# Selecting the experts of the first head from the first tile alone, and moving the next two heads' key matching into the first unit, in a fused mixer and expert-retrieval block

**Profile.** How to read it: one execution, slowest core, us unless ns; L and a number is a source line. 1 busy time by engine, 2 the same in 40 slices (tenths; PEclk the granted TensorE clock), 3 DMA queues, 4 the chain that set the end, 5 groups by cost and what they waited for, 6 DMA issues and landing times.

```text
span 3182.4 us, 24433 instructions
## 1 busy us (share of the span) xinstructions
PE 2822.3 (89%) x7566; PEld 1350.6 (42%) x7566; DVE 2287.0 (72%) x5635; ACT 587.4 (18%) x1125; POOL 1317.3 (41%) x1074
## 2 busy tenths in 40 slices
PE   8999899989999999899898999997777777777777
PEld 6777444434444444444344444433232322233222
DVE  1455476777688888887776777777777777777775
ACT  3321211131133233111112111111111111111110
POOL 3324143343344344433433344444444444444442
PEclk9999899999999999999999999999999999999999
DMA  4214599999999999999999999999999999999996
GB/s 149 80 61 146 214 421 421 403 418 410 400 385 419 419 413 415 419 417 400 417 357 415 415 412 421 413 405 421 422 421 421 422 421 422 411 417 414 422 414 283
DMA packets 189459, 1191.67 MB, mean 374 GB/s; under 512 B 20360, under 2 KB 29840, under 8 KB 56080
## 3 DMA queue, kind: packets, MB, share of 16 engines
q0 software_dynamic: 147456, 1073.81, 81.7%
q1 hardware_dynamic: 41872, 116.30, 9.8%
HBM read 1169.05 MB, written 20.98 MB: 374 GB/s over the span
## 4 chain that ended last, share of the span: by engine, by line
PE 52%; DMA 26%; DVE 14%; issue 5%; POOL 2%; ACT 1%; DVEq 0%; SPq 0%; ACTq 0%; POOLq 0%
PE banks L1197 28%; DMA row<-in_experts,index 25%; PE banks L867 6%; PE banks L1099 5%; DVE row L1807 3%; POOL row L818 2%; PE banks L924 2%; PE banks L926 2%; PE banks L925 2%; PE banks L1111 2%; PE banks L1121 2%; DVE diag L1688 1%; PE banks L1094 1%; DMA late_gates<-late_gates 1%; PE banks L880 1%
## 5 line engine op out<-in xcount | busy, mean ns | idle before, releaser
L1197 PE MATMUL banks<-row,diag 128*128 128x512 f32 x4096 | 1892.3, 614 | 325.3 <-DVE diag L1688 325.2
L818 POOL DMA_INDIRECT row<-in_experts,index x1024 | 1205.0, 1177 | 1623.2 <-PE banks L1197 1502.2
L1807 DVE CUSTOM_DVE_ANT_0 row<-row,hcur 128x1024 f32<-128x1024 f32 x1024 | 1232.8, 1224 | 544.5 <-DMA row<-in_experts,index 518.2
L1197 PEld LDWEIGHTS banks<-row,diag 128*128 128x128 f32 x4096 | 777.7, 195 | 1399.4 <-issue 867.2
L1425 ACT ACTIVATE gelu<-dots 128x2 f32<-128x2 f32 x512 | 104.2, 203 | 2073.6 <-DVE dots L1807 2073.2
L1688 DVE TENSOR_SCALAR diag<-params,gelu,gate 128x128 f32<-128x128 f32 x1024 | 307.2, 344 | 1.8 <-ACT gelu L1425 1.5
L867 PE MATMUL banks<-h2T,wq 128*128 128x512 f32 x512 | 225.2, 598 | 1.1 <-ACT h2T L1258 1.1
L799 POOL TENSOR_TENSOR w_low<-stage,w_high 128x1024 fp32r<-128x1024 f32 x46 | 112.1, 2437 | 207.9 <-ACT w_high L1251 207.9
L1099 PE MATMUL banks<-late_hT,late_stage 128*128 128x512 f32 x400 | 175.8, 592 | 0.1
L867 PEld LDWEIGHTS banks<-h2T,wq 128*128 128x128 f32 x512 | 98.2, 192 | 124.7 <-issue 123.2
L1425 ACT ACT_TABLE_LOAD x101 | 129.6, 1283 | 1.8
(11 more groups left out here) (239 smaller groups left out, 1899.0 us busy)
## 6 DMA issues: line engine op xcount, KB each, us to landing
stage<-in_weights SPq DMA_DIRECT2D x38, 512.0 KB, 3.5
late_stage<-in_weights SPq DMA_DIRECT2D x38, 512.0 KB, 7.8
wq<-in_w_query SPq DMA_DIRECT2D x16, 1024.0 KB, 8.9
row<-in_experts,index POOLq DMA_INDIRECT x1024, 17.1
stage<-in_w_out SPq DMA_DIRECT2D x8, 512.0 KB, 3.8
xt<-merged_branches SPq DMA_DIRECT2D x8, 512.0 KB, 12.5
hcur<-h SPq DMA_DIRECT2D x8, 512.0 KB, 8.7
late_x<-in_x SPq DMA_DIRECT2D x8, 512.0 KB, 30.9
```

The lines of the kernel that those rows point to most:

```text
L818: pool.indirect_dma_start(out=rows[s], out_offset=None, in_=experts_in, in_offset=bass.IndirectOffsetOnAxis(ap=mem.index[:, i % INDEXES, k ...
L1197: last = pe.matmul(y[i // PH % 2][:, c, :], mem.diag[:, n % DIAGS, :], rows[SLOT_OF[n]][:, D + c * GROUP:D + (c + 1) * GROUP], start=False ...
L1807: last = dve.tensor_tensor_reduce(out=u, in0=u, in1=hcur[:, t % 2, :], scale=1.0, scalar=0.0, op0=ALU.mult, op1=ALU.add, accum_out=mem.dot ...
```

**Starting point.**

- time, median of 3 runs: 3185.64 us (3183.54 to 3187.08)
- the profiled execution: 3184.24 us, span 3182.4 us
- busy: TensorE matmul / VectorE / ScalarE / GpSimd: 89% / 72% / 18% / 41%
- gathers of rows: 1024, 1073.81 MB of 1191.67 MB moved, 81.7% of 16 DMA engines' span
- 400 to 440 us: DMA share, GB/s, TensorE busy: 1.01, 421, 36.48 us
- 600 to 1400 us: DMA share, GB/s, TensorE busy: 1.01, 412, 766.91 us
- 1900 to 3180 us: DMA share, GB/s, TensorE busy: 0.99, 410, 1023.00 us
- chain that ended last: PE 52%, DMA 26%, DVE 14%, issue 5%

**Task.**

```python
def peer_ffn(x, w_q, keys_1, keys_2, u_tab, v_tab):
    q = (x @ w_q).reshape(B, S, PEER_HEADS, PEER_KEY_DIM)            # 8 heads, 256 wide
    s1 = jnp.einsum('bshd,nd->bshn', q[..., :PEER_HALF], keys_1)     # 128 keys
    s2 = jnp.einsum('bshd,nd->bshn', q[..., PEER_HALF:], keys_2)
    v1, i1 = lax.top_k(s1, PEER_TOPK)                                # 16 of each
    v2, i2 = lax.top_k(s2, PEER_TOPK)
    cand_s = (v1[..., :, None] + v2[..., None, :]).reshape(...)      # 256 sums
    top_s, pos = lax.top_k(cand_s, PEER_TOPK)
    idx = ...                                                        # expert numbers, of 16384
    gate = jax.nn.softmax(top_s, axis=-1)
    # for each token, head and one of 16 experts: two rows of 1024 floats
    act = jax.nn.gelu(jnp.einsum('thkd,td->thk', u_tab[idx], x)) * gate
    return jnp.einsum('thk,thkd->td', act, v_tab[idx])

x = x + merged @ w_out
x = x + peer_ffn(rmsnorm(x, ffn_norm_w), ...)
return rmsnorm(x, final_norm_w)
```

**Patch.** The first tile's query for head 0 is computed alone behind the turning of tile 0 (16 matmuls of 128 columns), copied by ScalarE, matched behind the turning of tile 1 and copied to `mem.scores`, from where VectorE selects for unit 0. Head 0 is then asked and matched in full as before, and head 1 asked; head 1's match, head 2's query products and head 2's match now stand in unit 0: the first two ahead of rows 4 to 7, the last ahead of rows 12 to 15. VectorE selects for units 1 and 2 within unit 0 (behind dot products 11 and on), where it had selected for unit 2 alone; the store of head 1's scores moves to the first unit, too.

```diff
--- before.py
+++ after.py
@@ -380,6 +380,7 @@
         h2_turned = mem.banks[:, BANKS + 2:, :].rearrange("p b c -> p (b c)").rearrange("p (k m) -> p k m", k=KO)
         match = mem.banks[:, BANKS + 2:, :].rearrange("p b c -> p (b c)").rearrange("p (t c) -> p t c", t=GT)
         FINAL = EARLY - 1
+        first_match = bank[:, (N_OUT + GT) % BANKS, 0:2 * NKEYS]
 
 
         late_bank = [mem.banks[:, BANKS + n, :] for n in range(BANKS)]
@@ -471,6 +472,10 @@
         x3_ready = sem("x3_ready")
         out_stored = sem("out_stored")
 
+        first_query_done = sem("first_query_done")
+        first_query_taken = sem("first_query_taken")
+        first_match_done = sem("first_match_done")
+        first_scores_ready = sem("first_scores_ready")
         mixw_in = sem("mixw_in")
         ffnw_again_in = sem("ffnw_again_in")
         late_x_in = [sem(f"late_x_in{t}") for t in range(GT)]
@@ -637,7 +642,6 @@
                 sp.dma_start(hcur[:, 0, :], h2_out[0]).then_inc(hcur_in[0], 16)
                 store_scores(0)
                 load_wq(3)
-                store_scores(1)
 
             def load_x(t):
                 sp.dma_start(x[:, t, :], x_in[t]).then_inc(x_loaded[t], 16)
@@ -762,6 +766,8 @@
                     late(i * PLACES + p)
                     if p > 0:
                         continue
+                    if i == 0:
+                        store_scores(1)
                     head = route_head(i)
                     if head is not None:
                         if head < PH:
@@ -1059,12 +1065,37 @@
 
             for g in range(EARLY):
                 group(g, g == FINAL)
-            for t in range(GT):
-                turn_h2(t)
-            for head in range(LEAD):
-                ask(2 * head)
-                ask(2 * head + 1)
-                match_keys(head)
+            def ask_first():
+
+                pe.wait_ge(h2T_ready, 1)
+                pe.wait_ge(wq_in[0], 16)
+                for c in range(2):
+                    for k in range(KO):
+                        last = pe.matmul(query[:, c, 0:P], wq[:, 0, k, c * P:(c + 1) * P], h2T[:, k, 0:P],
+                                         start=(k == 0), stop=(k == KO - 1))
+                    last.then_inc(first_query_done, 1)
+
+            def match_first():
+
+                pe.wait_ge(keys_in, 16)
+                pe.wait_ge(dve_taken, x2_taken(0, 0))
+                for c in range(2):
+                    pe.wait_ge(first_query_taken, c + 1)
+                    last = pe.matmul(first_match[:, c * NKEYS:(c + 1) * NKEYS], qhT[:, c, 0:P],
+                                     keys[:, c * NKEYS:(c + 1) * NKEYS], start=True, stop=True)
+                last.then_inc(first_match_done, 1)
+
+            turn_h2(0)
+            ask_first()
+            turn_h2(1)
+            match_first()
+            turn_h2(2)
+            turn_h2(3)
+            ask(0)
+            ask(1)
+            match_keys(0)
+            ask(2)
+            ask(3)
 
             def block_of(c, shape, **dims):
 
@@ -1203,13 +1234,21 @@
             for i in range(UNITS):
                 t, h = divmod(i, PH)
                 if h == 0:
+                    if t == 0:
+                        pe.wait_ge(first_scores_ready, 1)
                     begin(t)
                 for p in range(PLACES):
                     late(i * PLACES + p)
-                    if route_head(i) is not None and p == 0:
+                    if i == 0 and p == 1:
+                        match_keys(1)
+                        ask(4)
+                        ask(5)
+                    if i == 0 and p == 3:
+                        match_keys(2)
+                    if i > 0 and route_head(i) is not None and p == 0:
                         ask(2 * route_head(i))
                         ask(2 * route_head(i) + 1)
-                    if route_head(i) is not None and p == 1:
+                    if i > 0 and route_head(i) is not None and p == 1:
                         match_keys(route_head(i))
                     add_rows(i, range(2 * p * BATCH, 2 * (p + 1) * BATCH))
 
@@ -1260,6 +1299,8 @@
             def take_query(q):
 
                 act.wait_ge(query_done, q + 1)
+                if q < 2:
+                    act.wait_ge(first_match_done, 1)
                 if q >= 2:
                     act.wait_ge(match_done, (q - 2) // 2 + 1)
                 if q == 2 * PH:
@@ -1339,16 +1380,22 @@
                     high(g, chunk_number(OUT_ROUND, 0) + c + 2)
                 norm_x2(g, 0)
                 norm_x2(g, 1)
-                for t in range(GT):
-                    take_h2T(t)
-                    if t + 2 < GT:
-                        norm_x2(g, t + 2)
-                for head in range(LEAD):
-                    take_query(2 * head)
-                    take_query(2 * head + 1)
-                    take_match(head)
-                for head in range(LEAD):
-                    numerators(head)
+                take_h2T(0)
+                norm_x2(g, 2)
+                for c in range(2):
+                    act.wait_ge(first_query_done, c + 1)
+                    act.activation(qhT[:, c, 0:P], query[:, c, 0:P], ACT.Copy).then_inc(first_query_taken, 1)
+                take_h2T(1)
+                act.wait_ge(first_match_done, 1)
+                act.activation(mem.scores[:, 0], first_match.rearrange("p (c n) -> p c n", c=2), ACT.Copy).then_inc(
+                    first_scores_ready, 1)
+                norm_x2(g, 3)
+                take_h2T(2)
+                take_h2T(3)
+                numerators(0)
+                take_query(0)
+                take_query(1)
+                take_match(0)
 
             for g in range(EARLY):
                 group(g, g == FINAL)
@@ -1440,11 +1487,22 @@
                     chain.restart()
                 for b in range(BATCHES):
                     gelus(i, range(b, b + 1))
-                    if route_head(i) is not None and b == 1:
+                    if i == 0 and b < 2:
+                        take_query(2 + b)
+                    if i == 0 and b == 3:
+                        take_match(1)
+                    if i == 0 and b == 4:
+                        take_query(4)
+                    if i == 0 and b == 5:
+                        take_query(5)
+                        numerators(1)
+                    if i == 0 and b == 6:
+                        take_match(2)
+                    if i > 0 and route_head(i) is not None and b == 1:
                         take_query(2 * route_head(i))
-                    if route_head(i) is not None and b == 3:
+                    if i > 0 and route_head(i) is not None and b == 3:
                         take_query(2 * route_head(i) + 1)
-                    if route_head(i) is not None and b == 4:
+                    if i > 0 and route_head(i) is not None and b == 4:
                         take_match(route_head(i))
                     if h == 0 and t > 0 and b == 3:
                         finish(t - 1)
@@ -1522,6 +1580,9 @@
                 if i >= GT * PH:
                     dve.wait_ge(match_taken, head_of(i) + 1)
                     sets = [mem.late_scores[i % PH][:, i // PH % GT, c * NKEYS:(c + 1) * NKEYS] for c in range(2)]
+                elif i == 0:
+                    dve.wait_ge(first_scores_ready, 1)
+                    sets = [mem.scores[:, 0, c, :] for c in range(2)]
                 elif direct(i):
                     dve.wait_ge(match_taken, head_of(i) + 1)
                     sets = [key_scores[:, 0, c * NKEYS:(c + 1) * NKEYS] for c in range(2)]
@@ -1668,11 +1729,10 @@
                 for t in range(GT):
                     norm_x2(g, t)
                 dve.wait_ge(iota_in, 16)
-                for head in range(LEAD):
-                    best_of_sets(head)
-                    best_of_sums(head)
-                    indices(head)
-                    normalise(head)
+                best_of_sets(0)
+                best_of_sums(0)
+                indices(0)
+                normalise(0)
                 chain.restart()
 
             for g in range(EARLY):
@@ -1811,7 +1871,18 @@
                         diagonals(i, b - 1)
                     if t > 0 and h == 0 and b == FINISH_AT:
                         finish(t - 1)
-                    if i + LEAD < UNITS:
+                    if i == 0:
+                        if b == 5:
+                            best_of_sets(1)
+                            best_of_sums(1)
+                            indices(1)
+                        if b == 6:
+                            normalise(1)
+                            best_of_sets(2)
+                        if b == 7:
+                            best_of_sums(2)
+                            indices(2)
+                    elif i + LEAD < UNITS:
                         if b == 5:
                             best_of_sets(i + LEAD)
                         if b == 6:
```

**Estimate beforehand.** From about 400 us gathers fill the DMA engines, with TensorE nearly full beside them. A 19 us earlier first index is mostly given back: +4 to +9 us at unit 0's end, some 3 returned, about +3.5: 3189 us, range 3173 to 3200.

**Outcome.** The kernel needs nearly the same time, 0.29% more.

The changed kernel took 3195.72 us (median of 8 runs, 3192.98 to 3197.54), the kernel before beside it 3185.79 us: a ratio of 1.0029, 95% interval 1.0019 to 1.0040. By the medians it is 9.9 us slower. The profiled execution of the changed kernel took 3196.19 us, its span is 3194.4 us.

The account below looks back on a forecast made before the run.

Parts of the forecast that it names:

- the first index comes at about 351 us instead of 370, 19 us earlier: Before the first gather: selection needs only the small query, match and last tile's norm, so starts at about 342 to 343.
- the turns are stretched by some 4 us: Lead-in on TensorE: the turns take some 4 us more, so head 0's full query starts at about 345.5, not 341.62.
- hcur is issued near 360 us again and lands at perhaps 372 to 380: Load of hcur: issued only after the full query, behind gathers in flight; no dot product can start before it lands.
- about 10 us of TensorE idle behind the second selection: Unit 0: VectorE's second selection waits for head 2's match behind row 11, delaying the diagonals of rows 12 to 15.
- the end of unit 0 on TensorE: When TensorE finishes unit 0: claimed at 433 to 438 us, where it was 429.04, so +4 to +9 us.
- the rows from about 380 us: Start of unit 0's rows on TensorE: claimed from about 380 us instead of 393.5, once hcur has landed.
- The term of 3 us given back later: After unit 0: shorter gather waits, 15.91 and 8.26 us before, return some 3 us of the delay.
- level (0.38): Whole kernel: the case of a time within 0.2% of the kernel before, chance 0.38.
- slower (0.37): Whole kernel: the case of a time slower than the kernel before, chance 0.37.
- the head start in DMA runs out: Unit 0's gathers: the early start is used up in the next 13.73 us query, since the ring holds only 11 rows.

**Why the change was slower, and what the prediction had right.**

**The main cause.** The changed kernel is 9.9 us slower (3195.72 against 3185.79 us) because TensorE comes 12.8 us later to the end of unit 0 (112.0 us from the first turn of h2 to unit 1's query, where the kernel before needs 99.2), and it does not make that up: at TensorE's begin of the second tile it is 11.2 us later than the kernel before (763.14 against 750.22 us, both counted from the first turn at 331.41 and 329.67), and at that of the last tile 9.7 us (2862.93 against 2851.48). In the six variants of the changed kernel that were run this interval moved with the time (each against the kernel before, the interval first): +15.4 us with +15.4, +4.8 with +7.3, +3.8 with +3.4, +5.2 with +4.6, -1.5 with -1.4, -2.8 with -1.7. The 12.8 us are in two parts, from the traces: 4.4 us more from the first turn to the first full query (16.4 against 12.0), and 8.4 us more from there to unit 1's query (95.6 against 87.3), though both kernels do the same products in it. The kernel before has waits in this part as well (2.26, 2.13 and 1.23 us ahead of rows), so the waits below are not all extra.

**Where TensorE waits in unit 0.** Two waits in the changed kernel were each taken away by a run.
- It idles 4.49 us ahead of row 0, because hcur, the tile's normalised tokens that every dot product needs, lands late. Issued ahead of the query weights instead, it landed in 3.5 us, and the kernel took 3188.00 us, 7.7 less.
- It idles 6.88 us ahead of row 12, because head 2's match stands behind row 11 and VectorE selects from it before it writes the next diagonal. With that match ahead of row 8 the kernel took 3189.19 us, 6.5 less.
- With both moved it took 3183.76 us, 12.0 less and level with the kernel before (ratio 0.9992, 0.9983 to 1.0001).

A wait costs more than its idle time, as TensorE is slow behind it (and with the sooner match TensorE idled 2.49 us ahead of rows 14 and 15 instead, so that run's gain is not the whole of it). The first two lines are stretches of the changed kernel directly behind the two waits, the third the run with the early hcur in the place of the first: stretch, length, and busy time of TensorE, its weight loads, VectorE, ScalarE and GpSimd with counts. The last three numbers are the granted clock, the DMA share and GB/s:

```profile
386.37:390.00 3.63, 3.63 (x5) 1.56 (x6) 3.63 (x8) 0.61 (x2) 0.00 (x0) 0.50 1.02 424
433.70:437.00 3.30, 3.30 (x4) 1.51 (x5) 2.98 (x12) 1.34 (x2) 0.00 (x0) 0.50 1.02 406
```
```profile
381.00:388.00 7.00, 7.00 (x18) 3.12 (x17) 3.45 (x7) 0.20 (x1) 3.29 (x3) 1.00 1.02 431
```

0.50 is the lower of the engine's two levels, 1.2 GHz, and 1.00 is 2.4 GHz. Four rows took 9.41 and 9.88 us behind the waits, and 7.03 without one. The Trainium skill, "TensorE: Matmul & The Clock Gate", section "HAM oscillation — how this bites in real kernels", describes a wait for data that leaves the next burst of products to run at the lower clock; these rows agree.

**What carries the delay on.** The buffers of the gathers come free when TensorE has used them, so a late TensorE makes late gathers, and the DMA engines are full again from 480 us on (1.01). Over the 150 us from the first turn they moved 340 GB/s before and 306 GB/s in the changed kernel:

```profile
329.67:479.67 150.00, 138.49 (x371) 66.64 (x372) 89.76 (x248) 28.14 (x54) 46.06 (x43) 0.93 0.84 340
331.41:481.41 150.00, 133.58 (x381) 67.88 (x382) 81.95 (x233) 30.00 (x57) 41.45 (x39) 0.91 0.77 306
```

That is 51.0 and 45.9 MB, and the missing 5.1 MB are some 12 us at 421 GB/s (an estimate from these rows). In the eight kernels this rate goes from 347 and 345 GB/s down to 299 as the time goes from some 1.5 us under the kernel before to 15.4 us over it, so it follows the time about as well as TensorE's interval does, and no run separates the two. Shown is that TensorE's waits in unit 0 bring the delay about, since it goes with them; whether TensorE or the DMA engines then carry it to the end is not shown.

**The step "the first index comes at about 351 us instead of 370, 19 us earlier".** Right in kind, 3 us too much: it came at 353.95 instead of 369.94 us, 16.0 us earlier, of which 1.7 us are the later first turn of this trace. VectorE turned to the selection at 345.39 us, where the prediction had 342 to 343, directly behind the norm of the last tile. The small query took 6.77 us on TensorE, at a granted clock of 0.54.

**The step "the turns are stretched by some 4 us".** Right: 4.4 us.

**The step "hcur is issued near 360 us again and lands at perhaps 372 to 380".** Right in kind, and just short: it landed at 381.4. The 15.9 us to landing were within what the step allowed (12 to 20 us from 360), and the issue was what came late, at 365.48 us: it waits for head 0's full query, which the prediction itself had starting 4 us later than before. The time to landing in the views of the tile hcur, first of the kernel before, then of the changed one:

```profile
DMA to landing us min/median/max: 8.0/8.0/8.0
```
```profile
DMA to landing us min/median/max: 15.9/15.9/15.9
```

The new thing beside this transfer are the gathers: with the early start taken out and the rest of the change kept, it took 8.0 us again. The Trainium skill, "DMA: Bandwidth & Descriptors", section "Queues, rings and completion order", says that each DMA engine goes round-robin between the queues it has work for, a packet at a time. The trace agrees in so far as the plain load is neither shut out nor let through first, and takes twice its time.

**The step "about 10 us of TensorE idle behind the second selection".** The place was right: head 2's match, behind row 11. The size was 6.88 us of idle and 3.0 us of lower clock (9.88 us against 6.87 for the same four rows).

**The mis-sized term: the end of unit 0 on TensorE.** The prediction had TensorE there at 433 to 438 us, +4 to +9 us. It was 443.6, or +12.8 us counted from the first turn. The sum left out the lower clock behind each wait (2.5 and 3.0 us), and started the rows from about 380 us, where they began at 386.4. The term of 3 us given back later was about right in size: of 12.8 us at the end of unit 0 (from one trace of each kernel), 9.9 are left in the medians. Its reason, shorter waits for rows, did not show: the two waits of 15.91 and 8.26 us left the chain altogether, as TensorE's own work stood in their place. So the sum gave +3.5 us where +9.9 were measured. The forecast leaned to level (0.38) before slower (0.37), and its range of 3173 to 3200 us holds a kernel 12 us faster than the one before as well, so that the measured 3195.72 us lies in it says little for the size of the terms.

**The step "the head start in DMA runs out".** Right as a fact: from 400 to 480 us the engines' share fell from 1.01 to 0.76 and 0.75. A dry stretch does not cost by itself, though. With the early selection alone, the old order of heads 1 and 2, and hcur and the store of head 0's scores ahead of the query weights, the engines were just as dry (0.76 from 360 to 400 us), and the kernel took 3183.55 us, no more than before; in sum it was not behind with its data, with 345 GB/s over the 150 us from the first turn.

**What the early start is worth.** Nothing clear against the kernel before, and it cost time where the plain transfers stayed behind the query weights. The early selection with the old order of heads 1 and 2 took 3191.95 us, 7.3 more than before: the store of head 0's scores took 21.77 us beside the gathers and held ScalarE's copy of head 1's scores to 388.41 us, and the first dot product to 399.00. With that store and hcur put ahead of the query weights it was 3183.55 us. The new order without the early start took 3199.97 us, 15.4 more than before: the first rows then land with nothing to cover their latency, and TensorE idles 12.93 us ahead of row 0. In the new order, then, the early start wins back some 5.5 us (15.4 less 9.9). The first index 16 us earlier did not make any of the six kernels that had it clearly faster than the one before. By the traces, the buffers it fills come free only when TensorE gets to them, and in the kernel before, TensorE already used the time in which they fill, for head 2's query from 377.35 to 391 us.

**Left open.** No run took away the small query's 4.4 us with the early selection kept, so its share in the 9.9 us is from the traces alone. No run has the order of before and no early start with hcur and the store of scores issued ahead, so the 1.7 us by which the kernel with 3183.55 us stands under the one before can be the worth of that move as well as of the early start, and they are not clear of noise (ratio 0.9996, 0.9987 to 1.0005).

**What to carry to other kernels.**

An earlier start of one stage is worth only what the engine that frees its buffers can follow, so work out when that engine reaches its first piece and its last one in the first unit, not when the first transfer can go. When transfers in bulk are let loose earlier, look for every small load and store that used to run in their absence, and issue them ahead. When a product is moved behind others, ask which engine picks it up in the middle of its own stream: an engine that works in order passes the wait on to all that stands behind it.

**What the runs showed of the hardware that was not expected.**

- A load of 512 KB that took 3.5 us to land with the DMA engines nearly idle took 8.0 us behind 1.5 MB of other loads, and 15.9 us behind the same loads and beside gathers; a store of 384 KB behind 2 MB of loads took 7.0 us without gathers and 21.77 us beside them.
- After idle times of 4.49 and 6.88 us TensorE ran at a granted clock of 0.50 for over 3 us, so that four rows took 9.41 and 9.88 us instead of 7.03.
- A query of a quarter of the columns took 6.77 us where the full one, two products as well, took 16.80: 40% of the time for 25% of the columns. The granted clock, 0.54 over the one and 0.83 over the other, accounts for it: 6.77 times 0.54 is 26% of 16.80 times 0.83.
